# The context tile's conv gate and output product, moved out of the 1152-column stage into the expert selection

**Profile.** One profiled execution on the slowest core, in us unless ns is written; L12 is line 12 of the kernel. 1 busy time (PEld: TensorE's weight loads), 2 busy tenths in 40 slices (PEclk: granted clock), 3 DMA queues, 4 the chain that ended last, 5 costly groups with the idle time before them and its releaser, 6 DMA issues.

```text
span 2051.9 us, 32841 instructions
## 1 busy us (share of the span) xinstructions
PE 1979.9 (96%) x12823; PEld 1718.2 (84%) x12823; DVE 1166.4 (57%) x1618; ACT 748.6 (36%) x863; POOL 260.8 (13%) x272
## 2 busy tenths in 40 slices
PE   6999999999999999999999995899999999999995
PEld 4898989899999999999999884677777777777774
DVE  5655546485553232332111557887777777777766
ACT  7622221231111121121111432465556555555555
POOL 1010101010000000000000123111221111112215
PEclk9999999999999999999999997899999999999997
DMA  9011111225553111112332847768888778888888
GB/s 337 22 52 47 42 46 54 102 64 152 151 151 118 42 40 41 41 52 64 90 94 94 303 154 299 295 209 319 317 306 313 271 289 318 318 318 315 307 302 226
DMA packets 180679, 362.85 MB, mean 177 GB/s; under 512 B 11644, under 2 KB 101748, under 8 KB 179732
## 3 DMA queue, kind: packets, MB, share of 16 engines
q1 hardware_dynamic: 161552, 302.34, 40.7%
q0 software_dynamic: 18976, 59.81, 9.8%
q10 hardware_dynamic: 100, 0.03, 0.0%
HBM read 319.11 MB, written 43.03 MB: 176 GB/s over the span
## 4 chain that ended last, share of the span: by engine, by line
PE 86%; issue 4%; DVE 4%; DMA 3%; POOL 1%; ACT 1%; SPq 1%; POOLq 0%; DVEq 0%; ACTq 0%
PE ps L1003 11%; PE ps L1004 11%; PE ps L1005 11%; PE ps L1291 8%; PE ps L1293 8%; PE ps L1300 8%; PE ps L1309 7%; PE ps L1025 3%; PE ps L1026 3%; PE ps L1027 3%; PE ps L1207 2%; PE ps L1208 2%; PE ps L1209 2%; PE ps L1074 1%; PE ps L1075 1%
## 5 line engine op out<-in xcount | busy, mean ns | idle before, releaser
L2363 DVE TENSOR_TENSOR e_lo<-raw,e_hi 128x2048 fp32r<-128x2048 f32 x192 | 439.3, 2290 | 88.1 <-ACT e_hi L1750 88.1
L1750 ACT CAST e_hi<-raw 128x2048 fp32r<-128x2048 f32 x192 | 367.0, 1913 | 208.5 <-PE ps L1300 208.5
L1003 PE MATMUL ps<-h_hi,w_hi 128*128 128x384 f32 x936 | 313.9, 335 | 0.0
L1005 PE MATMUL ps<-h_hi,w_lo 128*128 128x384 f32 x936 | 313.1, 334 | 0.0
L1004 PE MATMUL ps<-h_lo,w_hi 128*128 128x384 f32 x936 | 313.1, 334 | 0.0
L1919 DVE TENSOR_TENSOR w_lo<-w_raw,w_hi 128x1024 fp32r<-128x1024 f32 x64 | 78.1, 1220 | 206.9 <-ACT w_hi L1473 206.0
L1003 PEld LDWEIGHTS ps<-h_hi,w_hi 128*128 128x128 f32 x936 | 175.8, 188 | 3.3 <-issue 3.3
L1004 PEld LDWEIGHTS ps<-h_lo,w_hi 128*128 128x128 f32 x936 | 175.8, 188 | 0.0
L1005 PEld LDWEIGHTS ps<-h_hi,w_lo 128*128 128x128 f32 x936 | 175.8, 188 | 0.0
L1291 PE MATMUL ps<-e_hi,x_hi 128*128 128x512 f32 x512 | 159.7, 393 | 0.2 <-ACT x_hi L1756 0.2
L1293 PE MATMUL ps<-e_lo,x_hi 128*128 128x512 f32 x512 | 157.9, 389 | 0.0
(11 more groups left out here) (315 smaller groups left out, 3311.9 us busy)
## 6 DMA issues: line engine op xcount, KB each, us to landing
raw<-in_w_gate_dram SPq DMA_DIRECT2D x64, 1024.0 KB, 8.0
raw<-in_w_up_dram SPq DMA_DIRECT2D x64, 1024.0 KB, 13.9
raw<-in_w_down_dram SPq DMA_DIRECT2D x64, 1024.0 KB, 10.3
w_raw<-in_w_in_dram SPq DMA_DIRECT2D x48, 512.0 KB, 4.0
ada_k<-in_w_ada_dram SPq DMA_DIRECT2D x32, 512.0 KB, 4.5
merged_d<-merged POOLq DMA_DIRECT2D x16, 576.0 KB, 4.5
ada<-in_w_ada_dram SPq DMA_DIRECT2D x7, 1024.0 KB, 15.3
ret_part<-merged_d POOLq DMA_DIRECT2D x8, 576.0 KB, 4.0
```

What stands on the lines that cost most here:

```text
L1003: pe.matmul(out, w_hi[:, slot, k, :], xh, start=(k == 0), stop=False)
L1005: mm = pe.matmul(out, w_lo[:, slot, k, :], xh, start=False, stop=(k == KD - 1))
L1750: act.copy(e_hi[u % 4][:].rearrange("p k n -> p (k n)"), raw[(u + 8) % 12][:].rearrange("p k n -> p (k n)"))\
L2363: dve.tensor_tensor(e_lo[u % 4][:].rearrange("p k n -> p (k n)"), raw[(u + 8) % 12][:].rearrange("p k n -> p (k n)"), e_hi[u % 4][:].rearr ...
```

**Old kernel.**

| | before |
|---|---|
| device time, median of 3 runs | 2052.39 us |
| profiled execution: its time, its span | 2053.58 us, 2051.9 us |
| PE busy | 1979.9 us (96%) |
| DVE busy | 1166.4 us (57%) |
| ACT busy | 748.6 us (36%) |
| POOL busy | 260.8 us (13%) |
| square of latent tile 7's `mix` product begins on ACT | 1240.40 us |
| latent affinities reach DVE for the choice | 1259.53 us |
| first rows turned by PE for expert 0 | 1310.27 us |
| first PE product of expert 1 | 1347.57 us |

**Computes.**

```python
def mixer(h, ...):
    proj = h @ w_in                                   # q, k, v, g_ret, cb, cc, cx, ga, gb
    ...
    y_ret = (jax.nn.silu(g_ret) * o) @ w_ret_o
    u = short_conv3(cc * cx, conv_w)
    y_conv = (cb * u) @ w_conv_o                      # z @ w_conv_o in the kernel
    merged = jax.nn.sigmoid(ga) * y_ret + jax.nn.sigmoid(gb) * y_conv
    return merged @ w_o, s_f, s_b

def expert_choice_ffn(h, w_router, w_gate, w_up, w_down):
    t = b * l
    cap = EC_CAPACITY_FACTOR * t // N_EXPERTS         # 128 latent rows, 16 context rows
    aff = jax.nn.softmax((hf @ w_router).astype(jnp.float32), axis=-1)
    vals, idx = lax.top_k(aff.T, cap)
    xs = hf[idx]
    hid = jax.nn.silu(xs @ w_gate) * (xs @ w_up)      # per expert
    out = (hid @ w_down) * vals[..., None]
    return jnp.zeros_like(hf).at[idx.reshape(-1)].add(out.reshape(-1, d))

def trunk_layer(x, cond, ...):
    m, s_f, s_b = mixer(rmsnorm(x, n_pre_mix) * (1.0 + sc1) + sh1, ...)
    x = x + g1 * rmsnorm(m, n_post_mix)
    h = rmsnorm(x, n_pre_ffn) * (1.0 + sc2) + sh2
    f = expert_choice_ffn(h, w_router, w_gate, w_up, w_down)
    return x + g2 * rmsnorm(f, n_post_ffn), s_f, s_b
```

**Modification.** The conv-output stage now computes latent columns alone: two banks of 512 columns in place of three of 384. The context tile's inputs are kept as whole f32 tiles (`h_ctx`, `z_ctx`), and its gate and conv output are made by `ctx_block`, plain f32 matmuls, with 8 MB of weights loaded again into slots of the expert's raw buffers. Half of them run between the routing steps of the last latent tiles, the rest in the latent selection; the context tile's `mix(8)` follows after round 11 of the selection. The context tile's residual, norms, routing and choice, and all of expert 0's context rows, now lie inside or behind the first expert, and the loads of most of expert 0's units follow `mix(8)`. The zeroing of the output buffer moves ahead to the conv stage.

```diff
 # TensorE
+            def project_latents(t, slot, hi, lo):
+                pe.wait_ge(w_lo_done, t + 1)
+                for b in range(2):
+                    ts = slice(CTX + HALF * b, CTX + HALF * b + HALF)
+                    for k in range(KD):
+                        out = ps[:, 3 * slot + b, :]
+                        pe.matmul(out, w_hi[:, slot, k, :], hi[:, k, ts], start=(k == 0), stop=False)
+                        pe.matmul(out, w_hi[:, slot, k, :], lo[:, k, ts], start=False, stop=False)
+                        mm = pe.matmul(out, w_lo[:, slot, k, :], hi[:, k, ts], start=False, stop=(k == KD - 1))
+                mm.then_inc(projected, 1)
+
+            def ctx_block(j, f):
+                if f == 0:
+                    pe.wait_ge(ctx_kept, 2)
+                    pe.wait_ge(block_in[j % 4], 16 * (j // 4 + 1) + (64 if j % 4 < 3 else 80))
+                held, at_ = (h_ctx if j < 4 else z_ctx), 2 * (j % 4) + f
+                out = ps[:, (0 if j < 4 else 2) + at_ // 4, at_ % 4 * P:(at_ % 4 + 1) * P]
+                for k in range(KD):
+                    mm = pe.matmul(out, w_ctx[j][:, k, f * P:(f + 1) * P], held[:, k, :], start=(k == 0), stop=(k == KD - 1))
+                if f:
+                    mm.then_inc(projected, 1)
...
-                project(T_CONVOUT + 2 * n, 0, h_hi, h_lo)
+                project_latents(T_CONVOUT + 2 * n, 0, h_hi, h_lo)
...
-                project(T_CONVOUT + 2 * n + 1, 1, z_hi, z_lo)
+                project_latents(T_CONVOUT + 2 * n + 1, 1, z_hi, z_lo)
...
-            mix_and_route(8, 0)
+            pe.wait_ge(x1_ready, 7)
+            ctx_block(0, 0)
+            ctx_block(0, 1)
+            turn_h2(6, 0)
+            ctx_block(1, 0)
+            route_parts(6)
+            ctx_block(1, 1)
+            route(6)
+            ctx_block(2, 0)
+            ctx_block(2, 1)
             turn_h2(7, 1)
+            ctx_block(3, 0)
             route_parts(7)
+            ctx_block(3, 1)
             route(7)
+            pe.wait_ge(x1_ready, 8)
+            ctx_block(4, 0)
             pe.wait_ge(aff_done, NT - 1)
...
             tr.then_inc(aff_turned, 1)
-            turn_h2(8, 0)
-            route_parts(8)
-            route(8)
-            pe.wait_ge(aff_done, NT)
-            pe.transpose(ps[0:EXPERTS, 3, 0:P], aff[:, 0, 0, :], ident).then_inc(aff_turned, 1)
+            ctx_block(4, 1)
+            for j in range(5, CTX_UNITS):
+                ctx_block(j, 0)
+                ctx_block(j, 1)
+            keep_busy(6, 12)
+            mix(8, 0, 0)
+            mix(8, 0, 1)
+            keep_busy(6, 8)
...
+            def first_expert():
+                for u in range(4):
+                    if u % 2 == 0:
+                        pe.wait_ge(x_hi_done, u // 2 + 1)
+                    latent(0, u, 0, x_hi, x_lo, x_lo_done)
+                turn_h2_ctx()
+                latent(0, 4, 2, x_hi, x_lo)
+                route_parts(8, h2T_c)
+                latent(0, 5, 2, x_hi, x_lo)
+                route(8)
+                latent(0, 6, 2, x_hi, x_lo)
+                latent(0, 7, 2, x_hi, x_lo)
+                pe.wait_ge(aff_done, NT)
+                pe.transpose(ps[0:EXPERTS, 4, 0:P], aff[:, 0, 0, :], ident).then_inc(aff_turned, 1)
+                for half in range(2):
+                    turn_hidden(half, half + 1)
+                turn_rows(1)
+                down(0, 8)
+                ... context choice turned and spread between down(0, 8) and down(0, 10)
+                down(0, 11)
+                pe.wait_ge(sel_read, 6)
+                pe.wait_ge(xc_turned, 1)
+                for u in range(4):
+                    context(u, 4, 0, xc)
+                for u in range(4, 8):
+                    context(u, 7, CAP_Q, xc)
+                pe.wait_ge(hc_turned, 1)
+                for u in range(8, 12):
+                    context(u, 7, 0, hcT)
...
 # the queue that loads weights
+            sp.wait_ge(projected, ctx_made(5))
+            load_unit(0, 3, True)
             sp.wait_ge(m_made, NT)
             load_unit(0, 1, True)
+            sp.dma_start(tabs_c[:], tabs[:, 0:5:2, :]).then_inc(tabs_in[0], 16)
+            sp.dma_start(x_res_c[:], xp).then_inc(xr_in[0], 16)
             load_unit(0, 2, True)
-            for u in range(4, 12):
+            for u in range(4, 8):
                 load_unit(0, u, True)
+            sp.wait_ge(parts_made, NT)
+            sp.wait_ge(ctx_scaled, 3)
+            load_unit(0, 8, True)
+            load_unit(0, 9, True)
...
 # ScalarE
+            def first_expert():
+                high(0, 0)
+                square_ctx_mix()
+                scale_ctx_mix()
+                high(0, 1)
+                high(0, 2)
+                high_rows(0)
+                high(0, 3)
...
 # VectorE
-            select(*latents, range(10))
-            top_logit(8)
-            affinities(8)
-            ... context affinities copied, 2 rounds of context choice, its rows spread
-            select(*latents, range(10, 12))
-            turn_context(0)
-            select(*latents, range(12, CAP_L // 8), ends=True)
+            select(*latents, range(11))
+            dve.wait_ge(m_hi_done, NT)
+            dve.tensor_tensor(m_lo[0][:], m_ctx[:], m_hi[0][:].bitcast(F32), ALU.subtract).then_inc(m_lo_done, 1)
+            select(*latents, range(11, CAP_L // 8), ends=True)
```

More of the change, by code:

```diff
@@ L77 @@
 LAST = EXPERTS - 1
+CTX_SLOT = [8, 11, 9, 10, 8, 11, 9, 10]
+CTX_UNITS = len(CTX_SLOT)
 H_BEHIND = {1: (3, 2), 2: (5, 2), 4: (7, 2)}
@@ L856, in gather_context @@
                     .then_inc(got_c, 16)
+            pool.wait_ge(m_in[0], 16 * 5)
+            for half in range(2):
+                ks = slice(4 * half, 4 * half + 4)
+                pool.wait_ge(act_evicted, EA_CONVOUT + KD + 2 + half)
+                pool_steps.did(pool.tensor_tensor(conv_ctx[:, ks, :], conv_ctx[:, ks, :], sig_ctx[:, ks, :], ALU.mult))
+                pool_steps.settle()
+                pool.tensor_tensor(m_ctx[:, ks, :], m_ctx[:, ks, :], conv_ctx[:, ks, :], ALU.add).then_inc(merged_ready, 1)
+            m_deviation(8, 0)
+            for b in range(2):
+                pool.wait_ge(h2_stored[b], 16 * 4)
+            pool.wait_ge(sel_read, 1)
+            gather_latents(0)
+            pool.wait_ge(tabs_in[0], 16 * 4)
+            pool.wait_ge(ctx_scaled, 1)
+            pool_steps.did(pool.tensor_tensor(x1_c[:], x1_c[:], tabs_c[:, 0, :], ALU.mult))
+            pool.wait_ge(xr_in[0], 16 * 5)
+            pool_steps.settle()
+            pool.tensor_tensor(x1_c[:], x1_c[:], x_res_c[:], ALU.add).then_inc(x1_ready, 1)
+            pool.wait_ge(x1_ready, NT)
+            pool.dma_start(yp, x1_c[:]).then_inc(x1_stored[0], 16)
+            x1_deviation(8, 0)
+            pool.wait_ge(ctx_scaled, 2)
+            pool_steps.did(pool.tensor_tensor(h2_own[:], h2_own[:], tabs_c[:, 2, :], ALU.mult))
+            pool_steps.settle()
+            pool.tensor_tensor(h2_own[:], h2_own[:], tabs_c[:, 1, :], ALU.add).then_inc(h2_ready, 1)
+            pool.wait_ge(ctx_scaled, 3)
+            pool.dma_start(h2_ctx_d, h2_c[:]).then_inc(h2_stored[0], 16)
+            gather_latents(1)
             pool.wait_ge(h2_stored[0], 16 * 5)
-            pool.wait_ge(sel_read, 1)
+            pool.wait_ge(sel_read, 4)
             gather_context(0)
[L863 to L873, removed]
             def add_latents(e):
@@ L1311, in context @@
                 mm.then_inc(raw_used, 1)
+            def first_expert():
[12 more added lines that the diff above has]
+                pe.transpose(ps[0:EXPERTS, 4, 0:P], aff[:, 0, 0, :], ident).then_inc(aff_turned, 1)
+                for half in range(2):
+                    turn_hidden(half, half + 1)
+                turn_rows(1)
+                down(0, 8)
+                pe.wait_ge(sel_ready, 2)
+                pe.transpose(ps[0:CAP_C, 4, 128:144], sel_v[0:EXPERTS, CAP_L:CAP], id16)
+                pe.transpose(ps[0:CAP_C, 4, 144:160], sel_f[0:EXPERTS, CAP_L:CAP], id16).then_inc(sel_turned, 1)
+                down(0, 9)
+                pe.wait_ge(sel_copied, 2)
+                pe.matmul(ps[:, 7, 0:2 * EXPERTS], flip[0:CAP_C, P:2 * P], sel_c[:], start=True, stop=True).then_inc(sel_flipped, 1)
+                down(0, 10)
+                down(0, 11)
[8 more added lines that the diff above has]
+                    context(u, 7, 0, hcT)
             def gate_and_up(e):
@@ L1330, in down, with expert @@
                 latent(e, u, 5, hT_hi, hT_lo, hT_lo_done)
-            def expert(e, first=False):
+            def expert(e):
                 gate_and_up(e)
[L1334 to L1342, removed]
+                pe.wait_ge(xc_turned, e + 1)
+                for u in range(4):
+                    context(u, 4, 0, xc)
+                pe.wait_ge(out_ready, 2 * e)
+                for u in range(4, 8):
+                    context(u, 7, CAP_Q, xc)
                 for half in range(2):
```

(105 more changed lines are left out.)

224 lines of the change are left out of this document (138 added, 86 removed).

**After the run.** Change in run time: +0.73%.

| | before | after |
|---|---|---|
| device time, median of 6 runs | 2052.43 us | 2067.36 us (2064.48 to 2068.89) |
| ratio to before, 95% interval | | 1.0073 [1.0062, 1.0084] |
| profiled execution: its time, its span | 2053.58 us, 2051.9 us | 2068.89 us, 2067.2 us |
| PE busy | 1979.9 us | 1991.6 us (96%) |
| first conv-output product | 941.81 us | 943.51 us |

The kernel after is 14.9 us longer: slower where a small gain was forecast, and above the top of the prediction's range. The lead of 21.4 us at tile 7 shrinks to 14.1 us at expert 0's first product. Then expert 0 takes 63.8 us in place of 36.0, and expert 1 takes 50.2 in place of 45.3. From expert 2 on, each expert takes as long in one kernel as in the other (45.4 us for most), and the end gives back 3.3 us of the 18.6.

What follows compares the result with a forecast made beforehand. TensorE was taken to bound the conv-output stage, and VectorE's latent choice the kernel behind it. The terms -25 + 5 + 2 + 10.7 + 2.5 + 3 = -1.8 us gave 2050.6 us, range 2038 to 2062.

Steps and rivals of the forecast that it cites:

- The conv stage gives back 25 us: Conv-output stage on TensorE: a block goes from 12.5 to 10.9 us, so 16 blocks give back 25 us, all on the path.
- Expert 0's first product comes about 5 us later, relative to the last latent mix: Start of expert 0: its rows are turned only after unit 2, loaded after mix(8); about 5 us later than before.
- The dropped clock costs 2 us: TensorE before expert 0's first product: the clock dropped in that gap costs 2 us more.
- The context rows cost 10.7 us of TensorE time: Expert 0 on TensorE: its context rows now follow it, 128 records in 7.1 us and 64 more, 10.7 us.
- Routing and choice cost 2.5 us between the units, the waits 3 us: Expert 0: context routing and choice add about 2.5 us; gather and hidden transposes before the context rows about 3 us waiting.
- Later loads keep up: Weight loads after expert 0's start: they keep up, with no term in the sum.
- The rival named in the prediction: Unit 2 or context rows come later still, expert 1's loads start late: +10 us, 2062 us; chance of slower 0.31.

**Why the prediction was wrong.**

**The main cause.** The change took 24.8 us out of the conv-output stage, but the context tile's dependent steps (residual, norms, routing, choice, gather, and expert 0's rows of the context), most of which used to run in the shade of the latent choice, came to stand in and around the first expert, where everything waits for them. From expert 0's first product to expert 2's the kernel took 81.3 us before and 114.0 after. Two groups of changes together undo the loss. With the context tile's w_o product (`mix(8)`) after round 8 of the latent choice in place of round 11, the kernel took 2059.6 us in place of 2067.4. With that, with expert 0's context rows and the chain in front of them taken out (gathers, gate and hidden transposes off expert 1's way), and with expert 1's weights loaded early, it took 2046.1 us, below the 2052.3 of the kernel before. The late `mix(8)` is thus worth 7.8 us, and the rows with their chain and the loads that wait for them 13.5, together more than the 14.9 by which the kernel got slower. The second version leaves out work that the kernel owes, so its figure bounds the cost and is no kernel to use.

**The step that failed.** The prediction had foreseen the rows' work on TensorE, and priced it rightly. What it got wrong was the waiting around that work: 3 us for waits, 2 us for the dropped clock and nothing for expert 1's loads, together 5. The trace shows 8.1, 6.7 and 4.9, together 19.7. That is 14.7 of the 17.1 us by which the profiled run missed the forecast.

The steps of the prediction, one by one:

1. *The conv stage gives back 25 us.* Right: it went from 199.7 to 174.9 us. But the lead at the last latent tile was 21.4 in this profile. TensorE was 1.7 us later at the first conv-output product, 1.5 of it already 148 us into the kernel. In the w_o stage it lost another 1.7 us, most of it in one wait behind a table for which VectorE waited 4.96 us (2.05 before). Why these two came late was not tried. In other runs of the same code up to that point the lead was up to 24.0, so some 2 us of this are of the single run.

2. *Expert 0's first product comes about 5 us later, relative to the last latent mix.* It was 7.3 (a lead of 21.4 became 14.1). The direction held, and so did the wait that was named: ScalarE turns expert 0's rows only behind unit 2 of its weights, which is loaded behind `mix(8)`. Unit 2 was there at 1295.02, 15.2 us after `mix(8)` had ended and not 10, and the first product at 1297.46 follows that cast. What I had overlooked is a second wait of the same length. The turn of the latent choice stands in TensorE's queue behind `mix(8)` and 8 fills (products on the identity that nobody reads): VectorE had the choice at 1277.6, waited 5.8 us and got it turned at 1283.6. Then the gather of rows took 9.2 us from the last row number to the first transpose, against 6.1 before. Loads ran beside it at 395 GB/s, against 105 before; that they slowed it was not tested by itself. With `mix(8)` after round 8 both waits shrink and the 7.3 us are gone: 71.2 us from tile 7 to expert 0's first product, as before the change.

3. *The dropped clock costs 2 us.* It was sized as one gap. The waits in expert 0 made several: unit 0, unit 4, the hidden transposes and unit 8 all ran partly at half clock, 6.7 us over their time at full clock by the trace. With fills of about the waits' length (18 calls took 9.6 us where the wait was 9.97) the kernel took 3.8 us less, with runs that overlap. Fills twice as long cost 5.4 us more than the kernel after, through the later start of expert 0.

4. *The context rows cost 10.7 us of TensorE time.* The size was right: 11.7 us with one wait of 1.0, and expert 1's first product follows them without a wait. What the prediction did not see is a second path of the same length. With the rows cut from 96 products to 12 the kernel got only 3.3 us faster, and a wait of 7.0 us for expert 1's first low part stood in their place. With expert 1's weights loaded early as well it got 0.4 us more: ScalarE's queue has the gate of the context rows ahead of expert 1's casts, and VectorE's has two gathers of context rows ahead of expert 1's low parts. Only with rows, chain and that order undone together did expert 0 give back 11.2 us (52.6 in place of 63.8), the rows' full time.

5. *Routing and choice cost 2.5 us between the units, the waits 3 us.* The work was 2.4 us. The waits came to 8.1, and only 1.0 of it stood before the context rows, where they were expected. TensorE waited 2.8 us for the context features, whose last addition Pool ended at 1313.8. Pool's last two operations there took 7.7 us beside VectorE's subtractions, where two such take 4.7 with VectorE at the choice; without that the wait would be about gone, which is argued from the rows and not tested. The other 1.7 and 2.5 us lie around unit 8: the loads of units 8 to 11 follow the context's routing, VectorE makes the low part of unit 8 before it ends the context affinities, and that of unit 9 before the hidden rows. No run separated these.

6. *Later loads keep up.* They did not. The last four loads of expert 0 and all of expert 1's came late, and expert 1 took 50.2 us in place of 45.3, with DMA at 390 GB/s. With the loads early, no rows and no gather ahead of its low parts it took 45.5. The rival named in the prediction was just this, at 2062 us; the measured time was 5 us beyond it.

In sum, against the -1.8 us of the prediction: 3.6 us less lead at the choice, 2.3 more at expert 0's start, 9.6 more in expert 0 (27.8 for the 18.2 of steps 3 to 5), 4.9 in expert 1, and 3.3 back at the end of the kernel. That is 17.1, which makes +15.3, the difference of the two spans. The 3.3 us come from the context tile's tail: the last latent write starts 18.6 us later than before (2031.53 and 2050.15), the context tile's write only 14.4 us later (2039.28 and 2053.70). Why was not traced. The start of expert 0 and the low clock overlap with what the rows and their chain cost, so the shares of the runs are not to be added up to a total.

**What to carry to other kernels.**

When work moves into the shade of another engine's wait, follow what hung on it. A context tile that is 11% of the columns has the same chain of norms, routing, gather and gate as the large part, and the waits along it, with the clock that drops in them, can cost more than its work: here 14.8 us against 13.1 in the first expert. Before pricing moved work by its TensorE time, write down for each in-order queue what stands behind it. Here a product on TensorE held back the turn of a choice that was ready, and once the rows were short, their gate held back four casts on ScalarE.

A cheap first experiment is to cut the work while its waits stay. Read it with care: if the time hardly follows, a second path of about the same length stands beside the work, and both have to go before either gives its price. It does not show that the work was free.

**What the runs showed of the hardware.**

- Pool and VectorE hold each other up. Pool's two-input operations on 128x1024 f32 took 2.34 us in the kernel before, when VectorE was at the choice. Beside VectorE's subtractions of 128x2048 most took longer, up to 4.27 us, and a subtraction took 3.85 to 4.45 us in place of 2.29. These are rows of the timelines of the kernel after:

```profile
1290.10 4.34 DVE L2533 TENSOR_TENSOR e_lo<-raw,e_hi 128x2048 fp32r<-128x2048 f32 x1 [4.82 <-DMA tabs_c<-tabs]
1294.36 4.45 DVE L2533 TENSOR_TENSOR e_lo<-raw,e_hi 128x2048 fp32r<-128x2048 f32 x1
...
1307.76 8.20 DVE L2533 TENSOR_TENSOR e_lo<-raw,e_hi 128x2048 fp32r<-128x2048 f32 x2 [0.56 <-ACT e_hi L1897]
...
1289.96 2.33 POOL L921 TENSOR_TENSOR x_c<-x_c,tabs_c 128x1024 f32<-128x1024 f32 x1 [2.79 <-DMA tabs_c<-tabs]
1292.43 4.24 POOL L924 TENSOR_TENSOR x_c<-x_c,x_res_c 128x1024 f32<-128x1024 f32 x1
...
1309.54 4.27 POOL L931 TENSOR_TENSOR h_own<-h_own,tabs_c 128x1024 f32<-128x1024 f32 x1
```

  The Trainium skill says in its page "GPSIMD Engine Reference", section 1 (Specifications), that GpSimd shares its SBUF interfaces with VectorE and contends with VectorE instructions that have two SBUF inputs. The trace agrees, and shows turns: Pool's operation of 1289.96 began first and took its usual 2.33 us; the subtraction of 1290.10 ended 2.15 us after it, about the 2.29 that it takes alone; Pool's next one, of 1292.43, ended 2.23 us after that, and the next subtraction 2.14 us after Pool. The rows look as if one waits for the whole operation of the other, a reading that no run tested by itself.
- TensorE's granted clock was 1.00 through the conv stage and 0.50 from 1294 to 1300, after the wait for the gathered rows, the levels of 2.4 and 1.2 GHz. The Trainium skill has these two levels in "TensorE: Matmul & The Clock Gate", Part 1, section "What's actually happening"; the two rows agree, and means between them, such as 0.89 for expert 0, are stretches with both.
- A plain f32 fill of 256 columns leaves two records, and each costs its own time: 11 calls took 4.75 us at a granted clock of 1.00, 0.43 us for one. The 36 calls in the wait for the rows took 17.3 us, 0.48 us for one, at a granted clock of 0.90 in the mean.
